# The branch part of each gate piece: its low half subtracted on GpSimd instead of VectorE

### Which function is being tuned?

```python
gates = jax.nn.sigmoid(h @ p["w_mgate"])            # (tokens, 4 * 1024)
merged = None
for i, y in enumerate(branches):                    # four branches, 256 columns each
    term = gates[..., i * D_MODEL:(i + 1) * D_MODEL] * (y @ p["w_branch"][i])
    merged = term if merged is None else merged + term
out = merged @ p["w_out"]
```

### What does the change do?

The fifth piece's low half is computed by GpSimd, at the step of the plan where VectorE computed it. It has a semaphore of its own, `branch_lo`; `lo_done` now counts the other four pieces only, so its targets are renumbered. The branch matmuls wait for `branch_lo`, and a load into a buffer that held a gate chunk waits for both.

```diff
             pieces_of[s.n] = n["pieces"]
+            if s.part == 0:
+                first_low[s.n] = n["lows"]
+            n["blows" if s.part == 4 else "lows"] += 1
+            s.of.last_low, s.of.last_blow = n["lows"], n["blows"]
+            lows_of[s.n], blows_of[s.n] = n["lows"], n["blows"]
...
                     if s.last and s.last.kind == "load":
-                        sp.wait_ge(lo_done, s.last.last_piece)
+                        sp.wait_ge(lo_done, s.last.last_low)
+                        if s.last.branch is not None:
+                            sp.wait_ge(branch_lo, s.last.last_blow)
...
             for s in plan:
+                if s.kind == "lowpart" and s.of.part == 4:
+                    a, b = s.of.rows
+                    pool.wait_ge(hi_done, s.of.piece)
+                    pool.tensor_tensor(w_lo[:, s.of.n % 2, a:b, :], raw_rows(s.of), w_hi[:, s.of.n % 2, a:b, :].bitcast(F32),
+                                       ALU.subtract).then_inc(branch_lo, 1)
...
-                if k == "lowpart":
+                if k == "lowpart" and s.of.part < 4:
                     s = s.of
                     a, b = s.rows
                     dve.wait_ge(hi_done, s.piece)
...
                         pe.wait_ge(yl_done, s.before["ysplit"] - (s.blk == 2))
-                        pe.wait_ge(lo_done, s.pieces)
+                        pe.wait_ge(branch_lo, s.blows)
```

More of the change, by code:

```diff
@@ L422, in number @@
                        "adat", "adav", "adas", "pieces", "raw", "pow", "es", "head", "comb", "cat", "hstat", "ysplit", "msplit", "mod",
-                       "square", "qturn", "kdecay", "ada", "asplit", "vec", "bkd", "kturn", "bturn", "rdec", "mturn"), 0)
+                       "square", "qturn", "kdecay", "ada", "asplit", "vec", "bkd", "kturn", "bturn", "rdec", "mturn", "lows", "blows"), 0)
     raw_total = [0] * EARLY
     chunk_used, first_piece = {}, {}
+    lows_of, first_low, blows_of = {}, {}, {}
     pieces_of, es_turn, head_to, qslot_sc, last_big = {}, {}, {}, {}, {}
@@ L464, in number @@
             new = s.j if s.pi and k in ("ztok", "out") else s.c if ctx_pair else s.n
-            s.pieces = pieces_of[new]
+            s.pieces, s.lows = pieces_of[new], lows_of[new]
             s.first = s.n not in chunk_used
             s.piece0 = first_piece[new] if new not in chunk_used else None
+            s.low0 = first_low[new]
             s.bank_free = last_big.get(s.bank)
@@ L490, in number @@
                 s.bk = n["bk"]
-                s.pieces = pieces_of[s.c if s.blk == 2 else s.n]
+                s.blows = blows_of[s.c if s.blk == 2 else s.n]
                 n["bk"] += 1
@@ L753, in build @@
         state_in, gain_in = sem("state_in"), sem("gain_in")
-        hi_done, lo_done = sem("hi_done"), sem("lo_done")
+        hi_done, lo_done, branch_lo = sem("hi_done"), sem("lo_done"), sem("branch_lo")
         big_done, big_evac, out_evac = sem("big_done"), sem("big_evac"), sem("out_evac")
@@ L1653, in _ @@
                     if i == 2 and s.piece0 is None:
-                        pe.wait_ge(lo_done, s.pieces)
+                        pe.wait_ge(lo_done, s.lows)
                     elif i == 2 and seg[0] == 0:
-                        pe.wait_ge(lo_done, s.piece0 + 1)
+                        pe.wait_ge(lo_done, s.low0 + 1)
                     for kt in range(*seg):
@@ L1659, in _ @@
                         if s.piece0 is not None and kt in (2, 4, 6) and i != 1:
-                            pe.wait_ge(lo_done if i else hi_done, s.piece0 + kt // 2 + 1)
+                            pe.wait_ge(lo_done if i else hi_done, (s.low0 if i else s.piece0) + kt // 2 + 1)
                         if token and (s.pi or s.kind == "gate"):
```

### What does the profiler show before the change?

How to read it: one execution, slowest core, us unless ns; L and a number is a source line. 1 busy time by engine, 2 the same in 40 slices (tenths; PEclk the granted TensorE clock), 3 DMA queues, 4 the chain that set the end, 5 groups by cost and what they waited for, 6 DMA issues and landing times.

```text
span 1351.6 us, 23458 instructions
## 1 busy us (share of the span) xinstructions
PE 1311.9 (97%) x7901; PEld 1129.8 (84%) x7901; DVE 879.2 (65%) x1741; ACT 555.4 (41%) x1208; POOL 78.3 (6%) x99
## 2 busy tenths in 40 slices
PE   5999999999999999999999999999999999999997
PEld 2899988887888987878889998888878899778886
DVE  2686676457674489865966767654766656764355
ACT  1675655234553322222344565542445523222231
POOL 1000000020000000100010000001100000001000
PEclk9999999999999999999999999999999999999999
DMA  9422221222123333364442212122220143214322
GB/s 345 157 65 74 71 79 32 63 86 79 32 64 98 106 110 102 109 203 149 132 154 78 67 40 79 40 64 79 78 71 33 36 156 121 79 40 125 125 79 78
DMA packets 102389, 127.61 MB, mean 94 GB/s; under 512 B 4140, under 2 KB 84744, under 8 KB 102280
## 3 DMA queue, kind: packets, MB, share of 16 engines
q1 hardware_dynamic: 98088, 112.47, 25.7%
q0 software_dynamic: 4192, 13.65, 3.3%
HBM read 119.80 MB, written 6.31 MB: 93 GB/s over the span
## 4 chain that ended last, share of the span: by engine, by line
PE 82%; DVE 10%; issue 4%; DMA 2%; ACT 1%; POOL 1%; SPq 0%; DVEq 0%; ACTq 0%; POOLq 0%
PE G L1666 32%; PE G L1662 20%; PE G L1664 8%; PE BK L1688 6%; PE TO L1796 3%; PE TP L1782 3%; PE S L1773 2%; DVE w_lo L1266 2%; DMA w_raw<-in_w_branch 1%; DVE ada_sum L1293 1%; PE BK L1686 1%; PE TP L1753 1%; PE S L1775 1%; PE S L1776 1%; DMA early_raw<-in_w_ada 1%
## 5 line engine op out<-in xcount | busy, mean ns | idle before, releaser
L1266 DVE TENSOR_TENSOR w_lo<-w_raw,w_hi 128x512 fp32r<-128x512 f32 x312 | 206.2, 686 | 79.7 <-ACT w_hi L1020 79.0
L1666 PE MATMUL G<-h_hi,w_hi 128*128 128x512 f32 (+1 forms) x960 | 210.7, 356 | 0.0
L1666 PE MATMUL G<-h_hi,w_lo 128*128 128x512 f32 (+1 forms) x960 | 209.7, 355 | 0.0
L1666 PE MATMUL G<-h_lo,w_hi 128*128 128x512 f32 (+1 forms) x960 | 207.6, 354 | 0.0
L1020 ACT ACTIVATE w_hi<-w_raw 128x512 fp32r<-128x512 f32 x312 | 182.0, 623 | 43.8 <-DMA w_raw<-in_w_branch 22.7
L1666 PEld LDWEIGHTS G<-h_hi,w_lo 128*128 128x128 f32 x960 | 162.4, 188 | 18.2
L1666 PEld LDWEIGHTS G<-h_lo,w_hi 128*128 128x128 f32 x960 | 162.2, 188 | 18.4
L1666 PEld LDWEIGHTS G<-h_hi,w_hi 128*128 128x128 f32 x960 | 160.8, 188 | 17.8 <-issue 0.3
L1162 ACT ACTIVATE work<-S,neg_max 128x640 f32<-128x640 f32 (+1 forms) x120 | 85.1, 709 | 127.5 <-DVE neg_max L1461 112.8
L1662 PE MATMUL G<-w_hi,h_hi 128*128 128x512 f32 x416 | 106.0, 394 | 0.8 <-ACT w_hi L1020 0.7
L1662 PE MATMUL G<-w_lo,h_hi 128*128 128x512 f32 x416 | 104.6, 391 | 0.0
(11 more groups left out here) (268 smaller groups left out, 1838.1 us busy)
## 6 DMA issues: line engine op xcount, KB each, us to landing
w_raw<-in_w_mgate SPq DMA_DIRECT2D x32, 1024.0 KB, 5.4
w_raw<-in_w_in SPq DMA_DIRECT2D x29, 1024.0 KB, 5.5
w_raw<-in_w_ada SPq DMA_DIRECT2D x17, 1024.0 KB, 5.2
w_raw<-in_w_branch SPq DMA_DIRECT2D x32, 256.0 KB, 5.8
w_raw<-in_w_out SPq DMA_DIRECT2D x8, 1024.0 KB, 5.1
early_raw<-in_w_ada SPq DMA_DIRECT2D x6, 1024.0 KB, 10.8
work<-gate_rows POOLq DMA_DIRECT2D x4, 512.0 KB, 4.1
za<-in_x_prompt POOLq DMA_DIRECT2D x2, 512.0 KB, 8.9
```

The lines of the kernel that those rows point to most:

```text
L1266: V.tensor_tensor(w_lo[:, s.n % 2, a:b, :], raw_rows(s), w_hi[:, s.n % 2, a:b, :].bitcast(F32), ALU.subtract).then_inc(lo_done, 1)
L1666: ins = mm(g[:, 0:toks.stop - toks.start], a[:, w, kt, c], b[:, kt, toks], start=first, stop=last)
```

### What were the times without the change?

| | before |
|---|---|
| time, median of 3 runs (lowest to highest) | 1353.61 us (1351.91 to 1354.32) |
| the profiled execution: its time, its span | 1353.36 us, 1351.6 us |
| TensorE matmuls, busy | 1311.9 us, 97% |
| VectorE busy | 879.2 us, 65% |
| ScalarE busy | 555.4 us, 41% |
| GpSimd busy | 78.3 us, 6% |
| granted TensorE clock, mean | 0.998 |

### What did the forecast say?

TensorE, busy 1311.9 of 1351.6 us, was taken to set the time; 22.0 us of VectorE work counted nearly all off the path, about 1 us won: 1353.61 - 1 = 1352.6 us, 8 times in 10 between 1349.3 and 1356.0.

### Faster or slower?

New time over old: 1.0032, so close to no change.

The changed kernel takes 1356.88 us (median of 10 runs, 1355.55 to 1362.40) where the kernel before takes 1353.41 us (1351.91 to 1354.32) on the same chip: the medians differ by 3.5 us, and the ratio, which is that of the means, is 1.0032, 95% interval 1.0020 to 1.0043. The profiled execution has a span of 1354.4 us, 2.8 us above the one before, and a granted clock of 0.998 like it.

A forecast was written before the change was run, and what follows sets the result against it.

The forecast's parts named there:

- 14% for slower: Whole kernel: chance 0.14 of slower, beside 0.22 for faster by over 0.2% and 0.64 for within 0.2%.
- 32 x 0.686 = 22.0 us of VectorE work: Gates: 32 subtractions (two layers, sixteen pieces each) at 686 ns leave VectorE; nearly all 22.0 us lies off the path.
- a tenth of TensorE's waits on it: TensorE's largest waits ended by VectorE, directly or through ScalarE: 10.4 us together, a tenth won, about 1 us.
- The rival: GpSimd's subtraction delays the norm powers or holds VectorE off memory; some ten pieces cost 0.5 us each: 1358.6 us; slower 0.14.
- The other half, the powers coming late: Attention's chain: GpSimd works in order; a subtraction of several us ahead of the norms' powers makes the chain late.
- The price of the subtraction on GpSimd: Each moved subtraction: guessed two to three times VectorE's time, 1.4 to 2.1 us, giving GpSimd 45 to 67 us more.
- The low half was ready in time: Branch matmuls, after 24 matmuls or 5.44 us of a chunk's first gate: even the long guess should be done.
- the weight buffer: Weight loads: the buffer should not be freed late, as its next load is asked for a good part of a gate later.

### Why was the prediction wrong?

The prediction was 1352.6 us, between 1349.3 and 1356.0, with 14% for slower; the kernel took 1356.88, 3.5 us more than before.

**The main cause: VectorE stands still while GpSimd reads the operands of its subtraction.** The kernel lost 3.5 us because VectorE instructions that TensorE waits for were held up beside GpSimd's subtractions. A GpSimd subtraction of 128x512 takes 1.3 us alone, 1.4 on average here. A VectorE instruction with two operands in SBUF that comes up in that time ends only after it: a multiplication of 0.54 us took 1.65, a pair of 1.41 us took 2.44. That happened at 18 of the 32 subtractions, 17.9 us together. With GpSimd filling the same tile at the same places for 1.7 us, which reads nothing, VectorE's busy time fell from 878.3 to 860.9 us and the time from 1356.88 to 1353.55 us, the time of the kernel before (ratio 1.0001). At 311 and 970 us, the same place in both layers, TensorE lost 0.50 and 0.55 us against the kernel before; with the fills it gained 0.60 and 0.55 there, and the 1.1 us between the two is the length of the stall. The Trainium skill states this rule in "SBUF — State Buffer", section "Who interferes with whom": a VectorE instruction with two SBUF inputs contends with a GpSimd instruction that reads SBUF and not with one that only writes it, and the one that comes second waits for the whole of the first. The traces agree on both halves: a stall of 1.03 us on the pair beside the subtraction, none beside the fills, and none (0.68 us) for an instruction with its second operand in PSUM. On who came second they agree at 16 of the 18 stalls; at two (471 and 1130 us) VectorE's instruction is recorded as begun 0.45 us before GpSimd's and was the longer one all the same, which stays unexplained.

**The step that failed: "32 x 0.686 = 22.0 us of VectorE work" taken away, nearly all off the path.** The sum treated GpSimd as a place where work is free for VectorE. With no low half at all VectorE was busy 860.3 us, 18.9 us less than the 879.2 before (neighbours overlap a little in the records, so it is less than 22.0); with the subtraction on GpSimd it was busy 878.3 us, 0.9 less. So 18.0 of the 18.9 us came back, as stalls.

**The stalls are not where the removed work was.** The prediction gave VectorE's relief a tenth of TensorE's waits on it, a gain of 1 us, and its sum has nothing for harm. The four stretches that lost time lose 0.5 to 1.2 us each. In the one at 576 us the subtraction had stood behind the sum that TensorE waits for, so taking it away gave that wait nothing, while GpSimd's, begun with an earlier part of that sum, held it up 1.03 us. With the four subtractions of these stretches put back on VectorE the kernel took 1354.75 us (ratio 1.0007, 0.9998 to 1.0016); they carry some 60 to 80% of the loss.

**The rival was named, and given too little.** The sentence on the other side had GpSimd's subtraction holding VectorE off the memory, ten pieces at 0.5 us of TensorE's time, 1358.6 us. That was the mechanism, with the size other than stated: in the trace of the changed kernel five stalls reach TensorE and cost it 0.4 to 1.2 us each. The other half, the powers coming late, did not show (VectorE's waits on them are 8.9 us in both traces for the larger group). It should have been the likely case and not a 14% one.

**What held.** The price of the subtraction on GpSimd, a guess of 1.4 to 2.1 us, was 1.41 on average. "GPSIMD Engine Reference" of the Trainium skill, section "Elementwise — side-by-side cycle accounting", gives about twice VectorE's time for such an instruction of 2048 elements; 1.29 us undisturbed against 0.686 is 1.9 times here. The low half was ready in time: no wait of TensorE names GpSimd.

**A second step failed: the weight buffer.** The prediction held that it would not be freed late, since its next load is asked for a good part of a gate later. The load is asked for long before: SyncE stood waiting for GpSimd's low half 30 times, 512.4 us together. Near 518 us the load left 1.60 us after the high half of the branch part, in the kernel before 0.75 us, and 0.7 of the 1.05 us that VectorE's relief had won at 489 us were lost with it. Sixteen of the loads left 0.6 to 1.8 us later, measured against TensorE's matmuls; others left earlier, by up to 4.0 us. With the fills, which take 1.7 us and hold the load a little longer, the time was 0.2 us below the kernel before, within the uncertainty. Letting the next load go when the high half is done, with the same fills, made it 1350.75 us, and dropping the low half with the same early load 1350.64. In these two kernels the raw rows have no reader after the high half; with a real subtraction the load must wait for it.

The traces of the two kernels with fills show in part how the 3.1 us split, from one execution of each. With the load held TensorE gains 0.60, 1.05 and 0.55 us at 311, 489 and 970 us, 2.2 us in all: VectorE has less to do there and nothing stalls, so this is read as its relief, twice the predicted 1 us. It loses 0.95 and 0.70 us at 527 and 580 us, and these losses are gone with the early load. No run has the early load without the relief.

### What carries over to other kernels?

Before moving an elementwise instruction with two SBUF operands from VectorE to GpSimd, count which VectorE instructions will run beside it: those with two operands in SBUF stand until it is done, so the relief can come back whole as stalls (18.9 us taken away, 18.0 given back). Judge the move by whether one of them is awaited by the bounding engine, and not by GpSimd being idle. And look at who frees the input buffer: a later last reader delays the next load, here worth 2.8 us with 32 of them.

### What was not expected of the hardware?

GpSimd's fill of a tile ran beside a VectorE instruction with two SBUF operands without either being longer: 1.41 us for the pair on `ada_sum`, as in the kernel before, and 526 ns on average for a 128x512 fill (519 to 545 over the 96). Only two VectorE instructions were over 0.1 us longer than in the kernel before, both multiplications of one tensor of 128x640 beside a fill (0.66 us instead of 0.55, at 352 and 1011 us). GpSimd's subtraction was held up in turn where it met a VectorE instruction already running: 1.61 us from 310.97, beside 0.48 us of VectorE from 310.95, against 1.28 undisturbed.
